# GLA outputs and gate logits issued block by block inside dense units, outputs and norm sums one unit later

**Profiler page.** One profiled execution on the slowest core, in us unless ns is written; L12 is line 12 of the kernel. 1 busy time (PEld: TensorE's weight loads), 2 busy tenths in 40 slices (PEclk: granted clock), 3 DMA queues, 4 the chain that ended last, 5 costly groups with the idle time before them and its releaser, 6 DMA issues.

```text
span 2551.3 us, 30196 instructions
## 1 busy us (share of the span) xinstructions
PE 2495.6 (98%) x11552; PEld 2045.1 (80%) x11552; DVE 1124.3 (44%) x1459; ACT 729.6 (29%) x1010; POOL 528.6 (21%) x231
## 2 busy tenths in 40 slices
PE   8999999999999999999999999999999999999997
PEld 6887888888888888887888888878778777778886
DVE  4424574333113311346322111377777777753434
ACT  4411122211111111124311101245555555541112
POOL 2121122122222222222222122211211212112212
PEclk9998899999999999999999999999999999999998
DMA  3110121111111111112222224233223323334222
GB/s 126 42 42 28 48 90 48 44 49 49 42 49 49 49 50 42 48 58 66 99 98 84 76 89 139 91 108 116 92 83 113 97 84 107 107 134 145 92 99 107
DMA packets 57484, 202.85 MB, mean 80 GB/s; under 512 B 6976, under 2 KB 7120, under 8 KB 57424
## 3 DMA queue, kind: packets, MB, share of 16 engines
q1 hardware_dynamic: 47056, 164.25, 20.3%
q10 hardware_dynamic: 10368, 37.75, 3.6%
HBM read 160.03 MB, written 41.94 MB: 79 GB/s over the span
## 4 chain that ended last, share of the span: by engine, by line
PE 96%; DVE 2%; issue 1%; DMA 1%; ACT 0%; DVEq 0%; SPq 0%; ACTq 0%
PE dense L551 28%; PE dense L552 28%; PE dense L553 28%; PE aux L784 2%; PE aux L768 1%; PE aux L769 1%; PE aux L797 1%; PE aux L796 1%; PE aux L659 1%; PE aux L656 1%; PE aux L731 1%; PE aux L581 0%; DVE att_p_lo L1535 0%; DMA residual<-kept_ya 0%; PE aux L573 0%
## 5 line engine op out<-in xcount | busy, mean ns | idle before, releaser
L551 PE MATMUL dense<-x_hi,w_hi 128*128 128x512 f32 x2512 | 1011.9, 403 | 16.6 <-DVE x_lo L1195 14.9
L552 PE MATMUL dense<-x_lo,w_hi 128*128 128x512 f32 x2512 | 985.3, 392 | 0.0
L553 PE MATMUL dense<-x_hi,w_lo 128*128 128x512 f32 x2512 | 985.2, 392 | 0.0
L468 POOL TENSOR_TENSOR w_lo<-w_raw,w_hi 128x1024 fp32r<-128x1024 f32 x197 | 475.0, 2411 | 1795.5 <-ACT w_hi L856 1795.5
L856 ACT CAST w_hi<-w_raw 128x1024 fp32r<-128x1024 f32 x197 | 207.2, 1052 | 1252.2 <-PE dense L553 1236.2
L551 PEld LDWEIGHTS dense<-x_hi,w_hi 128*128 128x128 f32 x2512 | 476.1, 190 | 109.6 <-issue 17.3
L553 PEld LDWEIGHTS dense<-x_hi,w_lo 128*128 128x128 f32 x2512 | 475.0, 189 | 102.3
L552 PEld LDWEIGHTS dense<-x_lo,w_hi 128*128 128x128 f32 x2512 | 476.6, 190 | 87.9 <-issue 1.2
L1236 DVE TENSOR_TENSOR work<-dense,rstd 128x1024 f32<-128x1024 f32 x135 | 165.0, 1222 | 722.6 <-PE dense L553 716.5
L551 PE MATMUL dense<-m_hi,w_hi 128*128 128x512 f32 x480 | 189.3, 394 | 0.2 <-DVE m_lo L1407 0.2
L552 PE MATMUL dense<-m_lo,w_hi 128*128 128x512 f32 x480 | 189.3, 394 | 0.0
(11 more groups left out here) (186 smaller groups left out, 2152.2 us busy)
## 6 DMA issues: line engine op xcount, KB each, us to landing
w_raw<-weights SPq DMA_DIRECT2D x197, 512.0 KB, 3.5
kept_qkv<-work ACTq DMA_DIRECT2D x24, 512.0 KB, 2.7
residual<-xT SPq DMA_DIRECT2D x16, 512.0 KB, 6.5
att_q<-kept_qkv SPq DMA_DIRECT2D x32, 256.0 KB, 4.1
att_k<-kept_qkv SPq DMA_DIRECT2D x32, 256.0 KB, 5.0
kept_x<-residual ACTq DMA_DIRECT2D x8, 512.0 KB, 2.7
att_v<-kept_qkv SPq DMA_DIRECT2D x8, 512.0 KB, 3.4
kept_mixed<-work ACTq DMA_DIRECT2D x8, 512.0 KB, 4.3
```

Of the source, the lines that this page charges most:

```text
L468: pool.tensor_tensor(WL[:, u.slot], WR[:, u.slot], WH[:, u.slot].bitcast(f32), ALU.subtract).then_inc(w_lo, 1)
L551: pe.matmul(dst, WH[:, u.slot, k], hi, start=(k == 0), stop=False)
L552: pe.matmul(dst, WH[:, u.slot, k], lo, start=False, stop=False)
L553: last = pe.matmul(dst, WL[:, u.slot, k], hi, start=False, stop=(k == nk - 1))
```

**Timings so far.**

| | before |
|---|---|
| time, median of 3 runs | 2545.62 us (2541.58 to 2547.19) |
| span of the profiled execution | 2551.3 us |
| PE busy | 2495.6 us (98%) |
| DVE, ACT, POOL busy | 1124.3, 729.6, 528.6 us |
| chain that ended last | PE 96%, DVE 2%, issue 1%, DMA 1% |
| idle of PE in the first 350 us | one wait of 10.5 us, at its start at 0 us |
| dense product, start to start, full clock / half clock | 0.227 us / 0.427 us |
| one block of outputs (6 records), start to start, full / half clock | 1.00 us / 1.77 us |
| norm sums of a head; scores of a head | 1.81 us; 2.05 us |
| gate logits, 59.86 to 64.11 us | 4.25 us |
| DVE after unit 15: L1236 1.23, L1362 | 3.35 us |
| DVE copy of scores L1315; mean L1323; reciprocal L1329 | 1.39; 1.23; 6.54 us |
| ACT root L933; copy L937; square L941 | 1.06; 0.99; 1.06 us |

**Reference program.**

```python
# h = rmsnorm(x); proj = h @ w_in -> q, k, v, g (gate of o), a (rank 16), and the conv's inputs
gate_logits = p_a @ w_gate_up + b_gate
log_a = log_sigmoid(gate_logits) / 16
# chunks of 64 tokens, b = cumsum(log_a) in the chunk
q_i, k_i, k_s = q * exp(b), k * exp(-b), k * exp(b_last - b)
scores  = where(causal, q_i @ k_i.T, 0)
o_intra = scores @ v
state_n = exp(b_last) * state_{n-1} + k_s.T @ v     # scan over 16 chunks
o = o_intra + q_i @ state_prev
o = rmsnorm(o, gla_norm_g) * silu(p_g)
x = x + concat([o, o_conv]) @ w_out
# then the FFN, and a second block with spatial gating and dilated attention
```

**Modification.** The gate logits, four products, are issued one at a time after the groups 9, 11, 13 and 15 of unit 3, and no longer together after that unit. The outputs of a head, eight blocks of three products, are issued one block at a time after the odd groups of a unit, and no longer together between two units. Outputs move from after units 13, 15, 17, 19 to inside units 14, 16, 18, 20, and the norm sums, with their steps on ScalarE and VectorE, from 14, 16, 18, 20 to 15, 17, 19, 21. The scores stay where they were, and no product is added or removed.

```diff
-AT_O = (13, 15, 17, 19)
-AT_NORM = (14, 16, 18, 20)
+AT_O = (14, 16, 18, 20)
+AT_NORM = (15, 17, 19, 21)
...
-            def gate_logits():
-                pe.wait_ge(tab_in, 32)
-                pe.wait_ge(a_there, 1)
-                for j in range(2):
-                    for t in range(2):
-                        last = pe.matmul(PA[:, 2 * j + t], WGU[:, j * P:(j + 1) * P],
-                                         WK[0:RANK, 0, t * HALF:(t + 1) * HALF], start=True, stop=True)
+            def gate_logits(g):
+                if g % 2 == 0 or g < 9:
+                    return
+                j, t = (g - 9) // 4, (g - 9) // 2 % 2
+                if g == 9:
+                    pe.wait_ge(tab_in, 32)
+                    pe.wait_ge(a_there, 1)
+                last = pe.matmul(PA[:, 2 * j + t], WGU[:, j * P:(j + 1) * P],
+                                 WK[0:RANK, 0, t * HALF:(t + 1) * HALF], start=True, stop=True)
+                if t:
                     last.then_inc(z_mm, 1)
...
-            def outputs(h):
-
+            def outputs(h, g):
+
+                if g % 2 == 0:
+                    return
                 rows = slice(h % 2 * DK, (h % 2 + 1) * DK)
-                pe.wait_ge(sc_sel, h + 1)
-                if h:
-                    pe.wait_ge(o_rd, h)
-                for b in range(NBLK):
-                    bank, col = 2 + b // 4, b % 4 * P
...
-                last.then_inc(o_mm, 1)
+                b = g // 2
+                if b == 0:
+                    pe.wait_ge(sc_sel, h + 1)
+                    if h:
+                        pe.wait_ge(o_rd, h)
+                bank, col = 2 + b // 4, b % 4 * P
+                pe.matmul(PA[:, bank, col:col + P], VTOK[:, b, h * DV:(h + 1) * DV], SC[:, h % 2, b],
+                          start=True, stop=False)
+                for c in (2 * b, 2 * b + 1):
+                    last = pe.matmul(PA[:, bank, col + c % 2 * CHUNK:col + (c % 2 + 1) * CHUNK],
+                                     ST[rows, h // 2, c], WK[rows, U_Q + h // 2, c * CHUNK:(c + 1) * CHUNK],
+                                     start=False, stop=(c % 2 == 1))
+                if b == NBLK - 1:
+                    last.then_inc(o_mm, 1)
...
             for u in range(1, U_OUT):
-                unit(Unit(u), between=norm1.get(u))
                 if u == AT_Z:
-                    gate_logits()
+                    unit(Unit(u), between=gate_logits)
+                elif u in AT_O:
+                    unit(Unit(u), between=functools.partial(outputs, AT_O.index(u)))
+                else:
+                    unit(Unit(u), between=norm1.get(u))
...
-                if u in AT_O:
-                    outputs(AT_O.index(u))
```

More of the change, by code:

```diff
@@ L23 @@
 from contextlib import ExitStack
+import functools
 import numpy as np
```

**Outcome.** New time over old: 1.0055, so slower.

The changed kernel takes 2560.93 us (median; 2556.37 to 2562.52), the kernel before 2546.4 us in the same comparison. The ratio is 1.0055, with a 95% interval of 1.0040 to 1.0071: slower by some 14 us. The two profiled executions lie closer together, at spans of 2551.3 and 2555.6 us; why is told further on.

What follows compares the result with a forecast made beforehand. TensorE was taken to bound the stage, 98% busy but not always at full clock. Terms: -25 us of low clock, +18 us of waits, +2 us of idle clock cost, about -5 to -6 us: 2540 us, range 2526 to 2553.

Steps and rivals of the forecast that it cites:

- Grouped outputs lower the clock, interleaved ones do not: Output groups and gate logits: grouped, TensorE's granted clock falls to 0.50; 1.0 us blocks among 1.36 us dense products hold it.
- The new waits: TensorE in the heads' stage: waiting for VectorE's and ScalarE's lists (mean, squares) was to cost 18 us together.
- What the waits do to the clock: TensorE's idle stretches in the heads' stage: they may themselves cost some clock, about 2 us.
- The gain of 25 us: Low-clock stretches at the four heads' outputs and the gate logits: removing their loss was to save 25 us in all.
- Equal work of the products, inside a unit or in a group: Outputs and gate logits on TensorE: the work of the products stays equal when interleaved, so no cost.
- The strongest opposite case: Mixed stream in the units: clock falls as in groups, only 3.4 us won, 18 us waits stand: 2560 us; slower 0.22.

**Why the prediction was wrong.**

The prediction was 2540 us, with 2526 to 2553 as the range, and faster as the likeliest side; the kernel takes 2560.93 us, slower by 14 us. The main cause: TensorE, which waited nowhere in the stage before but at its start, now waits 17.3 us for the mean and the squares of the head norm, and the low clock that begins with these waits takes another 11.6 us. Together that is 28.9 us, more than the 17 us or so that the interleaving gives. With VectorE's and ScalarE's lists put in another order, so that the waits fall to 1.1 us, and the same stream of products, the clock stays at 1.00 and the kernel takes 2531.95 us: 29 us less than the changed kernel and 16 us less than the one before. Two terms of the forecast were mis-sized, and together they make most of the 21 us by which it missed: the clock behind the waits by about 10 us and the gain by about 8 us.

- **Grouped outputs lower the clock, interleaved ones do not: right.** Before, each group of outputs brought some 10 to 13 us at a granted clock of 0.50, in its later blocks and on into the next unit, though TensorE had no idle time in the records there. In unit 14 of the changed kernel, with blocks of outputs among dense products and no wait, the clock is 1.00, and so in all units once the waits are gone.
- **The new waits: right.** Forecast were 18 us, from VectorE's and ScalarE's lists (2.8 and 4.7 us for the mean, 0.5, 2.9 and 7 us for the squares). The trace has 9.0 and 8.3 us, with longest ones of 6.1 and 5.9 us. Issued as one group, one unit later, the outputs bring no wait at all and 2549.73 us: the eight blocks between two units had been the slack in which VectorE reached the mean and ScalarE the squares.
- **What the waits do to the clock: the step that failed.** What idle stretches cost in clock was put at about 2 us, without a row to size it by; the trace has 11.6 us. The wait of 6.1 us is followed by 14.4 us at 0.51, through half of the interleaved unit, the wait of 2.9 us by 4.0 us at 0.59, the wait of 5.9 us by 5.7 us at 0.51; behind a wait of 2.4 us the clock is 1.00. With the waits for the mean alone taken away, 17.6 us of the stage go in the trace: 9.0 us of waits and 8.6 us of clock. The Trainium skill, in "TensorE: Matmul & The Clock Gate", section "What's actually happening", says that the slow clock is the idle state and that activity lifts it; the trace agrees for the waits of 6.1 and 5.9 us, in which the clock fell. Taken as idle time alone, that rule would not make the groups of outputs before slow, for TensorE had no idle time in the records there, and it was at 0.50 all the same: there the measurement decides.
- **The gain of 25 us: too large.** It was read from one profiled execution, in which the groups and the logits lost 25.1 us to the clock. What a group loses differs by run. In the trace with the gate logits alone inside their unit, which leaves the grouped outputs as they were, the four groups lost 17 us, where the profiled run of the kernel before has 21.7. The time of the kernel before goes with its clock over 25 runs (mean granted clock of a run, runs, median time):

```
0.985  1  2552.4 us      0.988  5  2548.5 us      0.990  5  2542.9 us
0.986  2  2551.3 us      0.989  4  2545.2 us      0.991  1  2540.3 us
0.987  7  2548.9 us
```

  The profiled run of before has 0.987 and a span of 2551.3 us, longer than that of any of these 25 (2538.6 to 2550.7 us). Not all of the spread lies in the groups: from the end of the stage on, where all the kernels do the same work, the six traces take from 2163.3 to 2168.2 us. Against the median of before the interleaving without waits gives 15.9 us, and 17.0 with its last wait of 1.1 us set aside, net of the 2.3 us of the next point: some 19 us, and not 25, is what the term was worth. The Trainium skill, in the same section of that page, says of the products at a kernel's start that how many of them run slow varies from run to run. What varies in these traces lies later, in the groups.
- **Equal work of the products, inside a unit or in a group: nearly.** The prediction put the difference at nothing. A block of outputs costs 1.03 us inside (2.39 us from one block to the next, less six dense products of 0.227 us) and 1.00 us in the group, 0.9 us for 32; the four gate products cost 1.4 us more inside.

The account of the two traces, at the end of the stage: -25.1 (low clock of before) + 17.3 (waits) + 11.6 (low clock behind them) + 1.4 + 0.9 = +6.1 us, against 6.2 us measured. With the two lists in the other order, the waits at 1.1 us and no low clock, the same sum is -21.7 us; that trace reaches the end of the stage at 362.55 us, 21.65 us earlier than before. For the medians, with the net gain as measured without waits: -17.0 + 17.3 + 12.8 = +13.1 us (2560.93 less the 2547.83 us of the 25 runs), which splits the difference and tests nothing, since it closes by construction. There 12.8 us is what the clock behind the waits takes in the timed runs, found as the rest: 29.0 us between the changed kernel and the one with the lists in the other order, less 16.2 us of waits. That a wait takes more clock in some runs than in others is likely (the changed kernel's runs of granted clock 0.991 took 2556 to 2560 us, those of 0.988 2562 us), but only one run of it was traced. Why the group of outputs lowers the clock without idle time was not tried.

The strongest opposite case that the prediction named, that the mixed stream with its idle stretches lets the clock fall as the groups did, gave 2560 us. It met the number, and half of its reason: the clock does fall, but because of the waits and not in the mixed stream itself. That the number fits is luck: the case kept nearly all of the old loss, where 11.6 us in the trace came back behind the waits and the loss to win was smaller.

**What to carry to other kernels.**

Work that stands as a group between two units of the bounding engine is also slack for the engines that feed it: before it is spread out, see how late the other engines' lists reach what the next step needs, and move those steps forward in the lists first (here the mean ahead of the convolution and the copy ahead of the root, worth 29 us). Count a wait of TensorE as the wait and the slow stretch that may follow it: here 7.1 us of clock behind a wait of 6.1 us, 2.8 behind 5.9, 1.7 behind 2.9, and none behind 2.4. A saving in clock is read from several runs, not from one trace.

**What the hardware showed.**

TensorE's granted clock fell to 0.50 with no idle time in the records, in groups of float32 products of 64 and 128 columns at 1.00 us per block of three, and the same blocks among 1.36 us of dense products kept it at 1.00. After a wait of 6.1 us the same interleaved stream ran 14.4 us at 0.51 before the clock came back, while 5.9 us of wait followed by norm sums and a plain dense unit ran 5.7 us at 0.51. Whether what comes behind a wait sets how soon the clock returns was not tried. In both waits the clock had fallen before the wait ended.
